# A transformer block in fp32 by split halves: order of work on the vector and scalar engines at seven places

**Trace summary.** How to read it: one execution, slowest core, us unless ns; L and a number is a source line. 1 busy time by engine, 2 the same in 40 slices (tenths; PEclk the granted TensorE clock), 3 DMA queues, 4 the chain that set the end, 5 groups by cost and what they waited for, 6 DMA issues and landing times.

```text
span 1395.0 us, 18199 instructions
## 1 busy us (share of the span) xinstructions
PE 1360.5 (98%) x6857; PEld 1154.8 (83%) x6857; DVE 955.6 (69%) x1682; ACT 495.8 (36%) x888; POOL 194.9 (14%) x218
## 2 busy tenths in 40 slices
PE   7999999999999999999999999999999998999997
PEld 6879889889888878888877888888888886888887
DVE  6667467467477774554677966677778778776765
ACT  6323313313334543122245523444344443222222
POOL 2002202202213000000014000000000013445441
PEclk9999999999999999999999999999999999999999
DMA  5211111111213210010032233144443449799602
GB/s 183 61 31 41 51 31 53 39 31 62 92 45 125 88 61 31 31 61 31 31 121 106 76 113 99 64 148 166 166 141 139 166 170 380 248 301 316 236 31 121
DMA packets 109271, 156.44 MB, mean 112 GB/s; under 512 B 6464, under 2 KB 67968, under 8 KB 109184
## 3 DMA queue, kind: packets, MB, share of 16 engines
q1 hardware_dynamic: 109184, 155.28, 32.7%
HBM read 112.79 MB, written 42.47 MB: 111 GB/s over the span
## 4 chain that ended last, share of the span: by engine, by line
PE 86%; DVE 7%; issue 2%; DMA 2%; ACT 1%; SPq 1%; POOL 0%; POOLq 0%; DVEq 0%; ACTq 0%
PE PS L1938 14%; PE PS L1940 14%; PE PS L1939 14%; PE PS L2277 8%; PE PS L2279 8%; PE PS L2278 8%; PE PS L2307 4%; PE PS L2309 4%; PE PS L2308 4%; PE PS L2089 1%; PE PS L2093 1%; PE PS L2091 1%; DVE SG L1468 1%; DVE xT L1565 1%; DMA xT<-forms 1%
## 5 line engine op out<-in xcount | busy, mean ns | idle before, releaser
L1938 PE MATMUL PS<-XH,WH 128*128 128x512 f32 (+1 forms) x480 | 186.6, 389 | 3.4 <-issue 3.3
L1940 PE MATMUL PS<-XH,WL 128*128 128x512 f32 (+1 forms) x480 | 181.0, 377 | 0.0
L1939 PE MATMUL PS<-XL,WH 128*128 128x512 f32 (+1 forms) x480 | 180.9, 377 | 0.0
L1565 DVE TENSOR_TENSOR xT<-PS,xT 128x512 f32<-128x512 f32 x128 | 87.6, 689 | 47.0 <-PE PS L1940 46.5
L1778 DVE TENSOR_TENSOR xT<-PS,xT 128x512 f32<-128x512 f32 x120 | 80.9, 688 | 43.2 <-PE PS L2309 42.6
L1938 PEld LDWEIGHTS PS<-XH,WH 128*128 128x128 f32 x480 | 90.8, 189 | 20.1 <-issue 4.4
L1940 PEld LDWEIGHTS PS<-XH,WL 128*128 128x128 f32 x480 | 90.7, 189 | 17.0
L1939 PEld LDWEIGHTS PS<-XL,WH 128*128 128x128 f32 x480 | 90.8, 189 | 15.7
L1938 PE MATMUL PS<-YH,WH 128*128 128x512 f32 x256 | 101.5, 396 | 0.7 <-issue 0.7
L1940 PE MATMUL PS<-YH,WL 128*128 128x512 f32 x256 | 99.8, 390 | 0.0
L1939 PE MATMUL PS<-YL,WH 128*128 128x512 f32 x256 | 99.7, 389 | 0.0
(11 more groups left out here) (403 smaller groups left out, 3515.4 us busy)
## 6 DMA issues: line engine op xcount, KB each, us to landing
forms_hi<-HS SPq DMA_DIRECT2D x56, 256.0 KB, 2.3
raw<-in_f_w_up_dram SPq DMA_DIRECT2D x11, 1024.0 KB, 5.5
rawE<-in_f_w_gate_dram SPq DMA_DIRECT2D x10, 1024.0 KB, 5.9
raw<-in_f_w_down_dram SPq DMA_DIRECT2D x40, 256.0 KB, 3.9
forms_lo<-U SPq DMA_DIRECT2D x32, 256.0 KB, 2.5
XH<-forms_hi SPq DMA_DIRECT2D x16, 512.0 KB, 6.5
raw<-in_a_w_in_dram SPq DMA_DIRECT2D x7, 1024.0 KB, 5.2
XL<-forms_lo SPq DMA_DIRECT2D x12, 512.0 KB, 7.5
```

The lines of the kernel that those rows point to most:

```text
L1565: v.tensor_tensor(xt, PS[:, g % NB, :], xt, ALU.add).then_inc(s_fd, 1)
L1938: mm(dst, wh, xh, start=(k == 0), stop=False)
L1939: mm(dst, wh, xl, start=False, stop=False)
L1940: last = mm(dst, wl, xh, start=False, stop=(k == len(tiles) - 1))
```

**Timings so far.**

| what | value |
|---|---|
| time, median of 3 runs | 1400.65 us (1398.64 to 1400.92) |
| the profiled execution's own time | 1396.8 us |
| its span in the trace | 1395.0 us, 18199 instructions |
| TensorE matmul (PE) busy | 1360.5 us, 98% |
| TensorE weight load (PEld) busy | 1154.8 us, 83% |
| VectorE (DVE) busy | 955.6 us, 69% |
| ScalarE (ACT) busy | 495.8 us, 36% |
| GpSimd (POOL) busy | 194.9 us, 14% |

**Task.**

```python
def reference(x, mem, ...):
    memn = rmsnorm(mem, norm_mem)
    h = x
    h = h + mlstm_mix(rmsnorm(h, norm_mix[0]), ...)          # projections, conv, gates, chunked scan, out
    h = h + cross_attn(rmsnorm(h, norm_x[0]), memn, ...)     # q from h, k and v from memn, softmax
    h = h + swiglu(rmsnorm(h, norm_ffn[0]), ...)             # (silu(x @ gate) * (x @ up)) @ down
    return rmsnorm(h, norm_final)

def cross_attn(xn, memn, w_q, w_kv, w_o):
    q = (xn @ w_q).reshape(Bsz, S, X_HEADS, X_DH)
    k, v = jnp.split(memn @ w_kv, 2, axis=-1)
    s = jnp.einsum('bshd,bmhd->bhsm', q, k).astype(F32) * (X_DH ** -0.5)
    p = jax.nn.softmax(s, axis=-1).astype(v.dtype)
    o = jnp.einsum('bhsm,bmhd->bshd', p, v).reshape(Bsz, S, D)
    return o @ w_o

def swiglu(xn, w_gate, w_up, w_down):
    return (jax.nn.silu(xn @ w_gate) * (xn @ w_up)) @ w_down
```

**Patch.** It reorders work, and adds or removes no arithmetic.

- Value strips: two normalized pieces of x are formed by VectorE before it splits the weight strip, and their low halves are made after it; ScalarE makes the high halves after its own part of the strip. Before, whole pieces (three, two, three and one per strip) were made after the strip's split.
- Last head's scan: ScalarE splits the next key strip after the scan step's exponentials and no longer ahead of them at three strips, and VectorE does the strip's low half before the middle scan step and no longer after it.
- Last head's attention: the softmax's scaling gets a place of its own, one to three groups before the attention step that needs it.
- Gates: the subtraction that waits for ScalarE's logarithm moves behind a weight split.
- Prologue: the gate weights are split before the first two pieces of x; two of ScalarE's squares move by one place.
- First gate and up strips: TensorE's sum of squares of the second half comes after the first up group, and the spread of its norms amid the second one.
- Change of stage: the residual of tile 1 is loaded earlier, because the second form takes tile 1's place; the last gate products move behind the second group of down products, and the first sums of down products ahead of the last sums of up products.

```diff
@@ -111,8 +111,8 @@
     EARLY = tuple(range(2, KT))
     PIECES = [(c, k) for c in (0, 1) for k in range(KT)]
-    PIECES += [(2, k) for k in EARLY] + [(3, k) for k in EARLY[:4]]
-    PIECES += [(2, k) for k in LATE] + [(3, k) for k in EARLY[4:]] + [(3, k) for k in LATE]
+    PIECES += [(2, k) for k in EARLY] + [(3, k) for k in EARLY[:3]]
+    PIECES += [(2, k) for k in LATE] + [(3, k) for k in EARLY[3:]] + [(3, k) for k in LATE]
     PIECES += [(c, k) for c in (4, 5) for k in range(KT)]
...
@@ -124,14 +124,15 @@
     part("wo", H - 1, 12, ("spread", 1, 0))
     part("wo", H - 1, 14, ("pieces", 2, (2,)))
-    part("mv", 0, "mid", ("pieces", 2, (3, 4, 5)))
-    part("mv", 1, "mid", ("pieces", 2, (6, 7)))
     part("mv", 0, "end", ("sumsq", 1, 1))
     part("mv", 2, 0, ("spread", 1, 1))
-    part("mv", 2, "mid", ("pieces", 3, (2, 3, 4)))
-    part("mv", 3, "mid", ("pieces", 3, (5,)))
+    for h, two in enumerate([[(2, 3), (2, 4)], [(2, 5), (2, 6)], [(2, 7), (3, 2)], [(3, 3), (3, 4)]]):
+        for c, k in two:
+            part("mv", h, 0, ("norms", c, (k,)))
+        for c, k in two:
+            part("mv", h, "mid", ("halves", c, (k,)))
     part("mv", 3, "end", ("pieces", 2, LATE))
-    part("mv", 3, "end", ("pieces", 3, (6, 7)))
+    part("mv", 3, "end", ("pieces", 3, EARLY[3:]))
     part("mv", 3, "end", ("pieces", 3, LATE))
...
@@ -149,6 +150,7 @@
     for p in range(4):
         part("xo", H - 2, (4, 7, 9, 12)[p], ("attn", H - 1, p))
+        part("xo", H - 2, (6, 8, 11, 14)[p], ("soft", H - 1, p))
 
...
@@ -334,7 +336,7 @@
         raw_last = QK4[1].rearrange("p k s -> p (k s)")
         xform = [xT[:, k, :].rearrange("p (u s) -> p u s", u=2) for k in range(KT)]
-        first_forms = xform[2:7] + [xform[1], xform[2]]
+        first_forms = [xform[k] for k in (2, 1, 3, 4, 5, 6, 2)]
         U11, U12, U21, U22 = U[:, 0, 0:HALF], U[:, 1, 0:HALF], U[:, 0, HALF:], U[:, 1, HALF:]
...
@@ -704,7 +706,7 @@
                     sp.wait_ge(s_fl, 1)
                     load_first(6)
-                    for i, k in ((2, 3), (3, 4), (4, 5), (5, 6), (6, 1)):
+                    for i, k in ((2, 1), (3, 3), (4, 4), (5, 5), (6, 6)):
                         sp.wait_ge(s_fl, i)
...
@@ -920,6 +922,8 @@
                     sc.activation(wi[:, e % 2, :], X0[:, 0:P], ACT.Exp, scale=-1.0, bias=mprev[:, e:e + 1]).then_inc(s_wi, 1)
                     sc.activation(ks[:, e % 2, :], X0[:, P:2 * P], ACT.Copy, scale=wa[:, e:e + 1]).then_inc(s_ks, 1)
+                if h == H - 1 and p in (5, 7, 9):
+                    split_hi(AT["mk", (p - 3) // 2] + 1)
                 if 1 <= p <= TT:
...
@@ -1108,8 +1114,8 @@
                 if 1 <= k <= 4:
                     late_tile(k + 3)
-                if 2 <= k <= 5:
-                    square_x(k + 2)
+                if 2 <= k <= 3 or 5 <= k <= 6:
+                    square_x(k + 2 - k // 5)
 
...
@@ -1134,7 +1140,8 @@
                     run_parts(n, r, todo)
                     if r == 0 and n != GATED:
-                        split_hi(n + 1)
+                        if kind != "mk" or h == 0:
+                            split_hi(n + 1)
                         if held:
...
@@ -1339,6 +1346,7 @@
                                            op1=ALU.min).then_inc(s_gd, 1)
                     link(v.tensor_scalar(lf[:, :], lf[:, :], 0.0, None, ALU.min))
+                if step == "log":
                     dve.wait_ge(s_ga, 2)
...
@@ -1477,29 +1485,33 @@
 
             def make_lo():
-                c, k = waiting.pop()
+                c, k = waiting.pop(0)
                 hi, lo, full = norm_in(c, k)
                 dve.wait_ge(s_xh, PAT[c, k] + 1)
                 v.tensor_tensor(lo, full, hi.bitcast(F32), ALU.subtract).then_inc(s_xl, 1)
 
+            def norm(c, k):
+
+                i = PAT[c, k]
+                if k == (EARLY if c in (2, 3) else range(KT))[0]:
+                    dve.wait_ge(s_rt, c + 1)
+                    if c == 1:
+                        dve.wait_ge(s_xta, 2 * NT)
+                if i >= 4 and c < 4:
+                    lo_ready(dve, *PIECES[i - 4])
+                if c == 4 and k == 0:
+                    dve.wait_ge(s_sc, 4 * H)
+                    dve.wait_ge(s_pv, 4 * H)
+                hi, lo, full = norm_in(c, k)
+                gain = (NORM_M, NORM_X, NORM_F)[c // 2] + k
+                v.scalar_tensor_tensor(out=full, in0=xT[:, k, (c % 2) * HALF:(c % 2 + 1) * HALF],
+                                       scalar=vcols[:, gain:gain + 1], in1=PS[:, BC[c], :], op0=ALU.mult,
+                                       op1=ALU.mult).then_inc(s_xnf, 1)
+
             def pieces(c, ks):
 
                 for k in ks:
-                    i = PAT[c, k]
-                    if k == (EARLY if c in (2, 3) else range(KT))[0]:
-                        dve.wait_ge(s_rt, c + 1)
-                        if c == 1:
-                            dve.wait_ge(s_xta, 2 * NT)
-                    if i >= 4 and c < 4:
-                        lo_ready(dve, *PIECES[i - 4])
-                    if c == 4 and k == 0:
-                        dve.wait_ge(s_sc, 4 * H)
-                        dve.wait_ge(s_pv, 4 * H)
-                    hi, lo, full = norm_in(c, k)
-                    gain = (NORM_M, NORM_X, NORM_F)[c // 2] + k
-                    v.scalar_tensor_tensor(out=full, in0=xT[:, k, (c % 2) * HALF:(c % 2 + 1) * HALF],
-                                           scalar=vcols[:, gain:gain + 1], in1=PS[:, BC[c], :], op0=ALU.mult,
-                                           op1=ALU.mult).then_inc(s_xnf, 1)
+                    norm(c, k)
                     if waiting:
...
@@ -1507,16 +1519,32 @@
                         make_lo()
 
+            def norms(c, ks):
+
+                if (c, ks[0]) == (2, EARLY[1]):
+                    make_lo()
+                for k in ks:
+                    norm(c, k)
+                    waiting.append((c, k))
+
+            def halves(c, ks):
+
+                for k in ks:
+                    make_lo()
+
+            def soft(h, p):
+
+                e = 4 * h + p
+                dve.wait_ge(s_ex, 2 * (e + 1))
+                link(v.reciprocal(acol8[:, e % 2, 6:8], acol8[:, e % 2, 4:6]))
+                for j in range(2):
+                    last = v.tensor_scalar(ptok[:, e % 2, j * M:(j + 1) * M], ptok[:, e % 2, j * M:(j + 1) * M],
+                                           acol8[:, e % 2, 6 + j:7 + j], None, ALU.mult)
+                last.then_inc(s_pn, 1)
+
             def attn(h, p):
-                if 1 <= p <= 4:
-
-                    e = 4 * h + p - 1
-                    dve.wait_ge(s_ex, 2 * (e + 1))
-                    link(v.reciprocal(acol8[:, e % 2, 6:8], acol8[:, e % 2, 4:6]))
-                    for j in range(2):
-                        last = v.tensor_scalar(ptok[:, e % 2, j * M:(j + 1) * M], ptok[:, e % 2, j * M:(j + 1) * M],
-                                               acol8[:, e % 2, 6 + j:7 + j], None, ALU.mult)
-                    last.then_inc(s_pn, 1)
+                if 1 <= p <= 4 and h < H - 1:
+                    soft(h, p - 1)
                 if p < 4:
...
@@ -1607,11 +1636,11 @@
             dve.wait_ge(s_vturn, 1)
             link(v.tensor_copy(vcols[:, :], PS[:, 0, 0:NVEC]))
-            pieces(0, (0,))
-            pieces(0, (1,))
             dve.wait_ge(s_wg, 16)
             link(v.tensor_copy(GW[:, :, SW:SW + GCOLS], wg_raw))
             v.tensor_tensor(GW[:, :, SW + GCOLS:], wg_raw, GW[:, :, SW:SW + GCOLS].bitcast(F32), ALU.subtract).then_inc(s_wgs, 1)
+            pieces(0, (0,))
+            pieces(0, (1,))
             pieces(0, (2, 3))
...
@@ -1633,8 +1662,6 @@
                     if split_late:
                         query_lo(*split_late.pop())
-                    if kind == "mk":
-                        run_parts(n, "mid", todo)
                     if NGROUPS[kind] == 1 or r in (1, 2):
...
@@ -1645,8 +1672,10 @@
                         elif n == GATED:
                             last.then_inc(s_wl0, 1)
-                    if kind == "mv":
+                    if NGROUPS[kind] == 1:
                         run_parts(n, "mid", todo)
+                    if (kind, h, r) == ("qk", 0, 2):
+                        gates("log", None)
                     evac(n, r)
...
@@ -1830,7 +1859,7 @@
                 if s == 0:
                     form_x_lo(1, 6)
-                if late:
+                if late and s + 1 < NS:
                     times_gate(j + 1, 0)
...
@@ -1850,34 +1879,37 @@
                     block_lo(s + 1, 4)
                 else:
-                    for f in range(3, 6):
+                    form_lo(3)
+                    combine_down(1, 0)
+                    combine_down(1, 1)
+                    for f in range(4, 7):
                         form_lo(f)
                 sum_out(s, 2)
-                if late:
+                if late and s + 1 < NS:
                     times_gate(j + 1, 1)
```

(49 more changed lines are left out.)

**Predicted.** The prediction took TensorE to bound the kernel: 16.1 us of waits and 3.5 us of clock put 19.6 us in reach, about 11.5 us counted, so 1400.65 - 11.5 gives 1389 us, between 1383.5 and 1395.5.

**Outcome.** Change in run time: -1.0%.

The changed kernel takes 1384.20 us (median of four runs, 1382.92 to 1387.74) against 1399.64 us for the kernel before in the same comparison (1396.78 to 1400.92): a ratio of 0.990, 95% interval 0.9877 to 0.9923, so 15.4 us less, and between 10.8 and 17.2 us by the interval. The profiled executions took 1382.92 and 1396.8 us, with spans of 1381.2 and 1395.0 us. What follows splits these 13.8 us of span.

The account below looks back on a forecast made before the run.

Parts of the forecast that it names:

- TensorE bounds the kernel, so only ended waits count; no arithmetic changes: Whole kernel: TensorE's matmuls fill 98% of the span, so moves on other engines count only where they end its waits.
- In the value strips ScalarE's earlier split and VectorE's two pieces in its wait end the wait and the clock loss: Value strips: the wait there, most of 6.0 us before weight strips, should go as ScalarE splits first and VectorE forms pieces.
- The clock behind two gaps, 3.5 us, comes back: Behind two gaps: granted clock of 0.91 over 20 us and 0.86 over 12 us, an estimated 3.5 us lost, within reach.
- The scan gives back half, because its neighbours behind are tighter: Last head's scan: its chain has tighter neighbours behind it, so half of its wait was counted as gain.
- The forecast's way to a slower kernel: Key strips and gate strip: exposed delay of the middle scan step and late pieces add some 15 us, about 1404; slower 0.04.
- At the change of stage most of the 4.3 us and the clock come back: Change of stage: most of 4.3 us of waits and the clock return, as gate products move and tile 1's residual loads earlier.
- move out of the way: Change of stage: two gate products that held VectorE 3.92 us ahead of the sums of down products no longer delay them.
- The prologue gives back half of its 1.9 us: Prologue: half of the 1.9 us wait for the gate weights was counted, as tighter neighbours stand behind it.
- The sum of squares gives back half of its 2.1 us: Norm of the second half: half of the 2.1 us wait before the sums of squares was counted, tighter neighbours standing behind.
- The softmax's 1.8 us: Last head's softmax: a 1.8 us wait listed among those the change aims at, with no separate share of gain stated.

**Why the forecast held, and which of its terms were off.**

The main cause of the measured gain: weight strips are now split in time for TensorE where the memory's value strips and the last head's scan run. In the profiled executions these two stretches give 6.1 and 3.7 us of the 13.8 us by which the span fell (1395.0 to 1381.2 us); 1.3 us of the 6.1 us is clock and not the change. Undone alone, the value strips made the changed kernel 5.0 us slower (1389.16 against 1384.20 us) and their stretch 4.7 us longer; the scan's order undone alone made it 4.7 us slower (1388.93 us; 3.9 us by the ratios to the kernel before on the same chip) and its stretch 3.6 us longer.

- *TensorE bounds the kernel, so only ended waits count; no arithmetic changes.* Right where it was tested. With the value strips or the scan put back alone, every later stretch up to the change of stage kept its length to within 0.1 us, so what TensorE gained in them was not given back there.
- *In the value strips ScalarE's earlier split and VectorE's two pieces in its wait end the wait and the clock loss.* Right: 6.1 us between the traces against 4.1 us of waits and about 1.8 us of clock that stood in the trace before. The way it works: before, ScalarE's split stood in program order behind copies that waited for VectorE, and VectorE's half stood behind ScalarE's split, so each strip went around both engines, 6.8 us for a strip with two pieces and 8.05 us for one with three, against 7.0 and 6.2 us once TensorE sets the pace. With two pieces in each strip, but each whole and after the strip's split, the stretch stayed 3.5 of the 4.7 us longer; so most of it is the order, and the count of pieces is worth 1.3 us.
- *The clock behind two gaps, 3.5 us, comes back.* Mis-sized as a gain of the change. With the value strips put back alone the same gap of 2.06 us was there and the granted clock was 1.00 over those 35 us, where it was 0.95 in the trace before. So 1.3 us of the 6.1 us belongs to the execution, not to the change. At the change of stage the clock came back in the trace after (1.00 over 50 us, 0.97 before), but it was 0.97 again in three of six executions with the new order.
- *The scan gives back half, because its neighbours behind are tighter.* Wrong: it gave 3.7 us, all of the 1.9 us before strips and most of the 1.4 us at the scan's transposes (0.5 us left), and somewhat more than these waits. VectorE used to wait 1.62 us for TensorE inside the scan step, and the split now fills that wait. The forecast's way to a slower kernel, some 15 us by the split's place ahead of the middle scan step and late pieces for the gate strip, did not show.
- *At the change of stage most of the 4.3 us and the clock come back.* Wrong in size, and the step that failed is that the gate products "move out of the way". They moved one group of down products later, all four in a row (2.49 us), and hold up that group's sum, so that TensorE waits 2.66 us where it was 2.73 us. The stretch got 3.1 us shorter in the two traces, but 1.7 us of that is clock: at the same lower clock the new order took 50.7 us in the mean of three executions and the old one 51.6 us in the mean of two, a gain of 0.9 us. With the old order put back alone the kernel took 1385.87 us, 1.7 us more, which the runs do not resolve. Nor were the 3.92 us ahead of the sums the two products' own time: GpSimd worked beside them from start to end, and four such products took 2.49 us with GpSimd idle.
- *The prologue gives back half of its 1.9 us.* Wrong in sign: the gate weights' wait became a wait for the first piece of x, 2.9 us. VectorE spends 1.2 us on the gate weights ahead of the first piece, and the strip ends about 0.5 us later at the same clock; the other 1.3 us between the two traces is clock. With the old order there put back alone, the time did not change measurably (1384.69 us).
- *The sum of squares gives back half of its 2.1 us.* Wrong in sign: its wait went, but VectorE begins the pieces behind the norm 1.25 us later (31.14 us behind the sum of squares after attention, and 29.89 us with the old order), reaches the first up products late, and TensorE waits 1.2 us there. The stretch is 0.7 us longer; with the old order put back alone the kernel took 1382.68 us, 1.5 us less, with intervals that overlap.
- *The softmax's 1.8 us.* It gave 2.4 us in the traces. The gates, whose 1.2 us the forecast did not list, gave 1.1 us. Neither was tested alone.

The forecast of 11.5 us less (1389 us) held against 15.4 us measured (10.8 to 17.2 us), and that is in part luck, for two reasons. Its terms do not add up to 11.5 us: 4.1 us and 1.8 us of clock in the value strips, up to 4.3 us and 1.7 us of clock at the change of stage, 1.8 us for the softmax and half of 1.9, 1.9 and 2.1 us make up to 16.7 us, or 11.4 us if the clock and the softmax are left out, and no reason is given for the difference. And the terms were off to both sides: the scan and the softmax gave more, the prologue and the sums cost time, and the change of stage gave less. Of the 13.8 us between the two profiled executions about 1.7 us is their clocks: 1.3 us in the value strips and 1.7 us at the change of stage, less 1.3 us in the prologue.

On the clock: matmuls of 512 columns start 0.43 us apart after the gap in the trace before (499.11 to 499.54 us) and 0.23 us apart with the value strips put back alone (494.72 to 494.95 us), the two levels of 1.2 and 2.4 GHz. The Trainium skill, on the page "TensorE: Matmul & The Clock Gate", section "Wait — 56ns, not 53.3ns?", gives 426.7 and 215.7 ns for these two; the trace agrees at the lower level and is some 10 ns slower at the full one. The same page, section "What's actually happening", states that the number of matmuls at the lower level differs from run to run of one kernel. The four runs of the changed kernel agree with that: their mean granted clock lay between 0.995 and 0.998.

**What to carry to other kernels.**

Where two in-order engines prepare an operand for a third, look at what stands in program order ahead of the first engine's part: if that waits for the second engine, each round pays both engines in series, and putting independent work of the second engine into that gap is worth more than evening out the amounts (3.5 against 1.3 us here). Moving a block of work past one deadline only pays if it has slack at the next; four gate products moved together met the next group's sum with the same wait. Cut the trace at marks on the bounding engine and add up the stretches: a wait list alone would have booked the moved sum of squares as a gain, and the stretch shows a loss. And compare the granted clock of a stretch before booking its difference to a change: 1.7 of the 3.1 us at the change of stage were clock.

**What the runs showed of the hardware.**

The granted clock after one and the same gap differs between executions. Behind a gap of 2.05 us TensorE ran at the lower level in the trace before:

```profile
498.73 0.59 PE L1938 MATMUL PS<-XH,WH 128*128 128x512 f32 x1 [2.05 <-issue]
499.11 0.63 PE L1939 MATMUL PS<-XL,WH 128*128 128x512 f32 x1
499.54 0.63 PE L1940 MATMUL PS<-XH,WL 128*128 128x512 f32 x1
```

Behind a gap of 2.06 us at the same place, in the changed kernel with the value strips put back alone, it ran at the full one:

```profile
494.41 0.47 PE L1969 MATMUL PS<-XH,WH 128*128 128x512 f32 x1 [2.06 <-issue]
494.72 0.39 PE L1970 MATMUL PS<-XL,WH 128*128 128x512 f32 x1
494.95 0.39 PE L1971 MATMUL PS<-XH,WL 128*128 128x512 f32 x1
```

In the prologue the clock was 0.86 from 12 to 24 us after the change and also with the old prologue put back, and 1.00 in the trace before. Around the change of stage it was 0.97 in five executions and 1.00 in three. So a difference of 1 to 2 us between two single traces can be the clock alone.

Some of VectorE's operations took longer while GpSimd worked beside them. A sum or product of 128x512 elements took 0.68 to 0.69 us with GpSimd idle, and 1.80 us for the sum with GpSimd's work on a weight strip beside it; two products with such work beside them took 3.92 us. The sums of 128x512 elements that read PS, the tile that TensorE writes, took 0.68 to 0.69 us in the trace after whether GpSimd worked beside them (97 times) or not. The cast of the gate weights, 128x64 elements, took 0.99 us beside GpSimd's work from 11.19 to 13.70 us, and 0.18 us in the kernel before, with GpSimd idle. This is read from which instructions ran at the same time; no run moved GpSimd's work alone. The cast in the changed kernel:

```profile
12.75 0.99 DVE L1640 CAST GW<-QK 128x64 fp32r<-128x64 f32 x1
```

The cast in the kernel before:

```profile
14.39 0.18 DVE L1613 CAST GW<-QK 128x64 fp32r<-128x64 f32 x1
```
